# Expert stage of a two-block transformer: later blocks of sorted tokens gathered half by half during the expert passes, six places for weight slabs

## Chip, cores and metric

The kernel runs on one core of one Trainium2 chip. The metric is device time in microseconds (us) for one execution, the median of several runs. The engines are named as in the profile: PE (TensorE, matmuls), PEld (its weight loads), DVE (VectorE), ACT (ScalarE), POOL (GpSimd), SP (SyncE, which here only issues DMAs).

## What is computed

256 tokens of width 1024 pass through two blocks, all in float32. The first block has a mixer and then a mixture of experts; the second block has four layers of feed-forwards and mixers. The change lies in the mixture of experts alone. Each token is sent to one of 4 groups (the largest of 4 logits), and inside its group to 2 of 8 experts:

```python
grp_idx = jnp.argmax(grp_logits, axis=-1)
...
top_val, top_idx = lax.top_k(sel_logits, TOP_K_IN_GROUP)
w_k = jax.nn.softmax(top_val, axis=-1) * p_grp[:, None]
...
def expert_step(acc, ws):
    wg, wu, wd, gate_col = ws
    y = (jax.nn.silu(hf @ wg) * (hf @ wu)) @ wd
    return acc + gate_col[:, None] * y, None
```

There are 32 experts; `wg` and `wu` are 1024x256, `wd` is 256x1024.

## The kernel before

**Blocks and passes.** The kernel sorts the tokens by group into five blocks of 128 slots. Blocks 0, 1 and 2 belong to three groups; blocks 3 and 4 share the largest group. A *gather* of a block multiplies the tokens by a 0/1 mask on PE (`gather_pe`, L1635), in two halves of 512 columns; DVE scales and shifts each half (`block_dve`, L1812), ACT rounds it to its high part (`block_hi_act`, L1748) and DVE takes the low part (L1817). The experts are worked in 40 *passes*, one expert on one block each: passes 0 to 7 on block 0, 8 to 15 on block 1, 16 to 23 on block 2, then 8 experts on blocks 3 and 4 in turn (24 to 39).

**A pass on PE** (`moe_pe`) has three equal parts of 12 matmuls of 512 columns: gate and up over the first half of the width (`gate_up_pe`), the transposes of the hidden rows of the pass before (`turn_h_pe`, L1679), gate and up over the second half, and `down_pe` of the pass before. Every product of float32 values is made as three products of high and low parts (`three`, L262 to L264), so ACT and DVE have work for each pass too. ACT takes SiLU (L1762) and the high part of the turned hidden rows (L1755); DVE takes the product of gate and up (L1832) and the low part of the turned rows (L1822).

**Weight slabs.** The weights of one expert come as three slabs of 1 MB: (expert, 0) and (expert, 1) for gate and up, (expert, 2) for down. SP loads a slab in two DMAs (`moe_load`, L1578), ACT makes its high part (`moe_hi`, L1602), DVE its low part (`moe_lo`, L1608). Before the change four places hold raw slabs and four pairs of tiles the split ones; a load waits until DVE has split the slab four places earlier.

**Order.** Each engine works its own list strictly in the order that the functions `moe_pe`, `moe_act` and `moe_dve` write. On ACT and DVE a pass n is: the first slab of pass n+1, the turned rows of pass n-1, the second slab of pass n+1, the block of pass n (only before pass 4), SiLU or the product of pass n, and the down slab of pass n. Blocks are gathered in the order 0, 3, 4, 1, 2: two before the first pass, the others in passes 0, 1 and 2; the masks are turned in pass 3 (`turn_masks_pe`, L1653). The *chain of the token weights* (on DVE from L1845 to L1904, one exponential and a table load on ACT, `slot_weights_pe` L1644 on PE) stands behind the first two slabs.

**End of the stage.** The blocks' results are split (`y_hi_act` L1766, `y_lo_dve` L1836), brought back to token order on PE (`scatter_pe`, L1707), and added to the tokens on DVE (L1949, L1950). The two first slabs of the next feed-forward, `ff0a`, are loaded (L243) and split (L250, L255; `head_act`, `head_dve`) inside this stretch.

Of the kernel before, what the change touches and what calls it, by code (L numbers as in the profile page):

```python
# [152 lines left out]
RING = 4  # L153
# [10 lines left out]
def build(nc, a, out):  # L164
# [11 lines left out]
    with ctx:  # L176
        raw = [sb(f"raw{s}", [P, 2048]) for s in range(3)]
        whi = [sb(f"whi{s}", [P, 2048], F32R) for s in range(3)]
        wlo = [sb(f"wlo{s}", [P, 2048], F32R) for s in range(3)]
        x = sb("x", [P, NT, D])  # L180
        act_f = sb("act_f", [P, KD, T])
        act_hi = sb("act_hi", [P, KD, T], F32R)
        act_lo = sb("act_lo", [P, KD, T], F32R)
        h_hi = sb("h_hi", [P, 2, T], F32R)
# [25 lines left out]
        raw3 = arena[:, 2560:4608]  # L210
        psum = ctx.enter_context(nc.psum_tensor("psum", [P, 8, 512], F32))
# [1312 lines left out]
        moe_loaded = [S(f"moe_loaded{r}") for r in range(RING)]  # L1524

# [34 lines left out]
        def moe_load(sp):  # L1560
# [3 lines left out]
            for s, (e, part, pos, j) in enumerate(SLABS):  # L1564
                r = s % RING
# [14 lines left out]
        def slab_pair(ap, part):  # L1580

            return ap.rearrange("p (k g n) -> p g k n", g=2, k=4) if part < 2 else ap.rearrange("p (g k n) -> p g k n", g=2, k=4)
# [9 lines left out]
        def moe_hi(act, s):  # L1592
            r, part = s % RING, SLABS[s][1]
            act.wait_ge(moe_loaded[r], 32 * (s // RING + 1))
            if s >= RING:
                slab_free(act, s - RING)
            elif r < 3:
                act.wait_ge(slab_used[r], PLAN.base["ff0a"][r])
            else:
                for w in range(2):  # L1600
                    act.wait_ge(slab_used[w], PLAN.base["ff0a"][w])
            act.activation(slab_pair(moe_whi[r], part), moe_raw[r].rearrange("p (g k n) -> p g k n", g=2, k=4), ACT.Copy)\  # L1602
               .then_inc(S("moe_hi"), 1)

        def moe_lo(dve, s):
            r, part = s % RING, SLABS[s][1]
            dve.wait_ge(S("moe_hi"), s + 1)
            dve.tensor_tensor(slab_pair(moe_wlo[r], part), moe_raw[r].rearrange("p (g k n) -> p g k n", g=2, k=4),  # L1608
                              slab_pair(moe_whi[r], part).bitcast(F32), ALU.subtract).then_inc(S("moe_lo"), 1)
# [15 lines left out]
        def gather_pe(pe, q):  # L1625

            b = BLOCK_ORDER[q]
            pe.wait_ge(S("moe_mask"), q + 1)
            for half in range(2):
                if q >= 2:  # L1630
                    pe.wait_ge(S("moe_block_f"), 2 * (q - 2) + half + 1)
                for c in range(4):
                    k = 4 * half + c
                    for t in range(NT):
                        last = pe.matmul(gathered(q, half)[:, c * P:(c + 1) * P], xn(t)[:, k * P:(k + 1) * P], mask(t, b),  # L1635
                                         start=t == 0, stop=t == NT - 1)
                last.then_inc(S("moe_gathered"), 1)
# [18 lines left out]
        def gate_up_pe(pe, n, half):  # L1656
# [25 lines left out]
        def down_pe(pe, n):  # L1682
# [12 lines left out]
            hi, lo = (ap[s % RING].rearrange("p (j n) -> p j n", j=2) for ap in (moe_whi, moe_wlo))  # L1695
# [15 lines left out]
        def moe_pe(pe):  # L1711
            gather_pe(pe, 0)
            gather_pe(pe, 1)
            for n in range(N_PASS):
                gate_up_pe(pe, n, 0)
                if n:
                    turn_h_pe(pe, n - 1)
                if n < 3:
                    gather_pe(pe, n + 2)
                elif n == 3:  # L1720
                    turn_masks_pe(pe)
                gate_up_pe(pe, n, 1)
# [21 lines left out]
        def block_hi_act(act, q):  # L1744
            b = BLOCK_ORDER[q]
            for half in range(2):
                act.wait_ge(S("moe_block_f"), 2 * q + half + 1)
                act.activation(block_part(b, 0, half), mod_part(q, half), ACT.Copy).then_inc(S("moe_block_hi"), 1)  # L1748
# [19 lines left out]
        def moe_act(act):  # L1768
            act.wait_ge(S("group_diff"), 1)
            act.activation(gexp, gexp, ACT.Exp).then_inc(S("group_exp"), 1)  # L1770
            block_hi_act(act, 0)
            moe_hi(act, 0)
            moe_hi(act, 1)
            act.wait_ge(S("pair_diff"), 1)
            act.activation(pair_e, pair_e, ACT.Exp).then_inc(S("pair_exp"), 1)
            act.activation(warm, warm, ACT.Silu)
            for n, (e, _, _, b, first_of, _) in enumerate(PASSES):
# [28 lines left out]
        def block_dve(dve, q):  # L1806
            b = BLOCK_ORDER[q]
            for half in range(2):
                dve.wait_ge(S("moe_gathered"), 2 * q + half + 1)
                for c in range(4):  # L1810
                    k = 4 * half + c
                    last = dve.tensor_scalar(mod_part(q, half)[:, c * P:(c + 1) * P], gathered(q, half)[:, c * P:(c + 1) * P],  # L1812
                                             modc[:, 3, k:k + 1], modc[:, 2, k:k + 1], ALU.mult, ALU.add)
                last.then_inc(S("moe_block_f"), 1)
            for half in range(2):
                dve.wait_ge(S("moe_block_hi"), 2 * q + half + 1)
                dve.tensor_tensor(block_part(b, 1, half), mod_part(q, half), block_part(b, 0, half).bitcast(F32), ALU.subtract)\  # L1817
                   .then_inc(S("moe_block_lo"), 1)
# [20 lines left out]
        def router_dve(dve, done):  # L1839
# [64 lines left out]
            dve.tensor_tensor(oh1, oh1, oh2, ALU.add).then_inc(S("moe_weights"), 1)  # L1904
# [747 lines left out]
```

## Time and profile before

| what | value |
|---|---|
| median of 3 runs | 2955.35 us (2952.78 to 2956.75) |
| the profiled execution's own time | 2953.98 us |
| its span | 2952.2 us |
| PE busy / share of the chain that ended last | 94% / 82% |
| DVE, ACT busy | 54%, 42% |
| mean granted PE clock | 0.97 |

Of the profile's views three are used. The timeline has one row for an instruction or a run of equal ones: its start, how long it took, engine, line, operation, what it writes and reads, and in brackets how long its engine was idle before it and what ended that. The view by windows gives, for a stretch of time, the busy time of each engine, the granted PE clock and the traffic. The view of DMAs gives packets, MB and the time from issue to landing.

### The profile page before, as it was taken

The numbers are of one execution on the slowest core, as the hardware profiler recorded it, in microseconds if no ns is written. First come the engines' busy times: TensorE is split into PE (matmuls) and PEld (weight loads), VectorE is DVE, ScalarE is ACT, GpSimd is POOL, SyncE is SP. The second block draws the span as 40 slices with busy tenths as digits, with TensorE's granted clock in tenths as the row PEclk, the third lists the DMA queues.
The fourth block names the chain that finished last, engine by engine and source line by source line (L and its number), as shares of the span: only waits on it lengthen the run. The fifth ranks groups of instructions, "written<-read, shape, count | busy, mean of one in ns | idle before, by whom it ended". The sixth has DMA issues, their size and how long they took to land.

```text
span 2952.2 us, 44429 instructions
## 1 busy us (share of the span) xinstructions
PE 2787.2 (94%) x18450; PEld 2516.6 (85%) x18450; DVE 1601.5 (54%) x1579; ACT 1231.2 (42%) x1436; POOL 176.6 (6%) x278
## 2 busy tenths in 40 slices
PE   6778978999999999999999999999989999999999
PEld 5756877877789987998999998999879999996998
DVE  5793558885554535545456545445444454454544
ACT  3202236764343444434345434344444444345443
POOL 7400000000000000000000000000000000000000
PEclk8898989999999999999999999999989999999999
DMA  7342137995445542555545555554415555543453
GB/s 228 106 139 83 58 145 281 366 343 180 146 163 187 172 150 98 196 190 185 188 168 165 185 185 185 173 184 163 154 54 203 183 175 185 187 156 107 165 185 127
DMA packets 344256, 508.68 MB, mean 172 GB/s; under 512 B 9696, under 2 KB 290304, under 8 KB 344144
## 3 DMA queue, kind: packets, MB, share of 16 engines
q1 hardware_dynamic: 337776, 484.15, 48.1%
q0 software_dynamic: 5792, 20.78, 2.0%
q10 hardware_dynamic: 576, 2.20, 0.2%
q8 instruction: 78, 1.28, 0.2%
q14 instruction: 34, 0.28, 0.0%
HBM read 506.04 MB, written 1.05 MB: 172 GB/s over the span
## 4 chain that ended last, share of the span: by engine, by line
PE 82%; DVE 9%; ACT 3%; DMA 3%; issue 1%; POOL 1%; SPq 1%; DVEq 0%; POOLq 0%; ACTq 0%
PE psum L262 24%; PE psum L263 24%; PE psum L264 24%; DVE wlo L1608 1%; DMA raw<-in_w_up 1%; PE psum L914 1%; PE psum L2091 1%; DVE act_lo L431 1%; PE psum L2090 1%; ACT whi L1602 1%; DVE arena L1101 1%; PE psum L2092 1%; PE psum L2093 1%; DMA raw<-in_w_down 1%; DVE wlo L255 1%
## 5 line engine op out<-in xcount | busy, mean ns | idle before, releaser
L255 DVE TENSOR_TENSOR wlo<-raw,whi 128x2048 fp32r<-128x2048 f32 x331 | 761.0, 2300 | 613.1 <-ACT whi L250 613.1
L262 PE MATMUL psum<-act_hi,whi 128*128 128x256 f32 x3440 | 984.4, 286 | 33.2 <-DVE wlo L255 16.7
L263 PE MATMUL psum<-act_lo,whi 128*128 128x256 f32 x3440 | 981.1, 285 | 0.0
L264 PE MATMUL psum<-act_hi,wlo 128*128 128x256 f32 x3440 | 980.7, 285 | 0.0
L250 ACT ACTIVATE whi<-raw 128x2048 fp32r<-128x2048 f32 x331 | 631.9, 1909 | 388.6 <-PE psum L264 361.2
L262 PEld LDWEIGHTS psum<-act_hi,whi 128*128 128x128 f32 x3440 | 668.3, 194 | 41.9 <-issue 32.3
L263 PEld LDWEIGHTS psum<-act_lo,whi 128*128 128x128 f32 x3440 | 668.6, 194 | 3.0 <-issue 0.2
L264 PEld LDWEIGHTS psum<-act_hi,wlo 128*128 128x128 f32 x3440 | 668.0, 194 | 0.0
L262 PE MATMUL psum<-whi,h_hi 128*128 128x512 f32 x760 | 297.9, 392 | 3.4 <-DVE h_lo L1822 3.4
L263 PE MATMUL psum<-wlo,h_hi 128*128 128x512 f32 x760 | 297.1, 391 | 0.0
L264 PE MATMUL psum<-whi,h_lo 128*128 128x512 f32 x760 | 295.7, 389 | 0.0
L638 ACT ACTIVATE scratch<-psum 128x512 f32<-128x512 f32 x88 | 52.8, 600 | 343.8 <-PE psum L264 343.8
L1608 DVE TENSOR_TENSOR wlo<-raw,whi 128x2048 fp32r<-128x2048 f32 x72 | 164.8, 2291 | 35.2 <-ACT whi L1602 34.6
L262 PE MATMUL psum<-whi,act_hi 128*128 128x256 f32 x576 | 164.1, 285 | 11.6 <-DVE act_lo L478 7.2
L262 PEld LDWEIGHTS psum<-whi,h_hi 128*128 128x128 f32 x760 | 143.0, 188 | 33.9 <-DVE h_lo L1822 6.0
L671 DVE TENSOR_TENSOR scratch<-scratch,psum 128x512 f32<-128x512 f32 x88 | 60.5, 688 | 201.3 <-ACT scratch L638 201.3
L264 PEld LDWEIGHTS psum<-whi,h_lo 128*128 128x128 f32 x760 | 142.7, 188 | 30.7
L263 PEld LDWEIGHTS psum<-wlo,h_hi 128*128 128x128 f32 x760 | 143.0, 188 | 26.5
L264 PE MATMUL psum<-whi,act_lo 128*128 128x256 f32 x576 | 163.0, 283 | 0.0
L263 PE MATMUL psum<-wlo,act_hi 128*128 128x256 f32 x576 | 162.9, 283 | 0.0
L1602 ACT ACTIVATE whi<-raw 128x2048 fp32r<-128x2048 f32 x72 | 137.7, 1914 | 25.3 <-DMA raw<-in_w_up 14.8
L644 ACT ACTIVATE h_hi<-scratch 128x512 fp32r<-128x512 f32 x80 | 50.5, 631 | 215.6 <-PE psum L264 215.6
(481 smaller groups left out, 3303.0 us busy)
## 6 DMA issues: line engine op xcount, KB each, us to landing
raw<-in_ff_w_in SPq DMA_DIRECT2D x176, 1024.0 KB, 5.0
raw<-in_ff_w_out SPq DMA_DIRECT2D x88, 1024.0 KB, 4.9
raw<-in_w_gate SPq DMA_DIRECT2D x48, 512.0 KB, 4.9
raw<-in_w_up SPq DMA_DIRECT2D x48, 512.0 KB, 6.5
raw<-in_w_down SPq DMA_DIRECT2D x48, 512.0 KB, 5.7
raw<-in_a_w_qkv SPq DMA_DIRECT2D x24, 1024.0 KB, 5.1
raw<-in_w_ada SPq DMA_DIRECT2D x20, 1024.0 KB, 5.2
raw<-in_c_w_qkv SPq DMA_DIRECT2D x12, 1024.0 KB, 5.1
```

What stands on the lines that cost most here:

```text
L250: act.activation(whi[s][:], raw[s][:], ACT.Copy).then_inc(hi_ready[s], 1)
L255: dve.tensor_tensor(wlo[s][:], raw[s][:], whi[s][:].bitcast(F32), ALU.subtract).then_inc(lo_ready[s], 1)
L262: pe.matmul(out_ap, lhs[0], rhs[0], start=first, stop=False)
L263: pe.matmul(out_ap, lhs[0], rhs[1], start=False, stop=False)
L264: return pe.matmul(out_ap, lhs[1], rhs[0], start=False, stop=last)
L431: dve.tensor_tensor(act_piece(act_lo, piece), whole, act_piece(act_hi, piece).bitcast(F32), ALU.subtract)\
L638: act.activation(sil, psum[:, step_banks(i)[0], :], ACT.Silu).then_inc(S("sil"), 1)
L644: act.activation(h_hi[:].rearrange("p m t -> p (m t)"), h_raw, ACT.Copy).then_inc(S("h_hi"), 1)
L671: dve.tensor_tensor(h_raw, sil, psum[:, step_banks(i)[1], :], ALU.mult).then_inc(S("h_raw"), 1)
L914: last = pe.matmul(ada_bank(j), c_act[:, k:k + 1].to_broadcast([P, P]), slab[:, k, :], start=k == 0, stop=k == KD - 1)
L1602: act.activation(slab_pair(moe_whi[r], part), moe_raw[r].rearrange("p (g k n) -> p g k n", g=2, k=4), ACT.Copy)\
L1608: dve.tensor_tensor(slab_pair(moe_wlo[r], part), moe_raw[r].rearrange("p (g k n) -> p g k n", g=2, k=4), slab_pair(moe_whi[r], part).bitca ...
```

## The change

The blocks are gathered in the order 0 to 4. Before the first pass only block 0 is gathered. Each half of the others is gathered in a pass of its own (`BLOCK_AT`: passes 2, 4, 8, 10, 13, 15, 18, 20), and the masks are turned in pass 22. On ACT and DVE the work on such a half stands at the end of the pass, behind the down slab. The chain of the token weights moves ahead of the first block's low parts and of the first slabs on DVE, and ahead of the first block on ACT; `slot_weights_pe` stands before pass 0. There are six places for slabs in the same memory: a slab's low part overwrites its raw values, so a load now waits until PE has used the slab that held the place, and ACT's split waits for nothing but the load. The two slabs of `ff0a` are loaded when the last slabs in places 0 and 1 are used, and split on ACT behind the last block's result and behind `moe_down` 40, the last pass's down.

```diff
+N_PLACES = 6
...
+for _n, (_e, _, _, _, _, _) in enumerate(PASSES):
+    for _part in range(3):
+        _used_at[SLAB_OF[_e, _part]] = 4 * _n + (1, 3, 8)[_part]
+PLACE, BEFORE, USE = [], [], []
+for _s in range(N_SLABS):
+    _holders = {p: max((s for s in range(_s) if PLACE[s] == p), default=None) for p in range(N_PLACES)}
+    _p = min(range(N_PLACES), key=lambda p: -1 if _holders[p] is None else _used_at[_holders[p]])
+    PLACE.append(_p)
+    BEFORE.append(_holders[_p])
...
-        BLOCK_ORDER = (0, 3, 4, 1, 2)
+        BLOCK_ORDER = tuple(range(N_BLOCKS))
+        BLOCK_AT = {2: (1, 0), 4: (1, 1), 8: (2, 0), 10: (2, 1), 13: (3, 0), 15: (3, 1), 18: (4, 0), 20: (4, 1)}
+        TURN_AT = 22
...
-        moe_raw = [raw[0][:], raw[1][:], raw[2][:], raw3]
-        moe_whi = [whi[0][:], whi[1][:], whi[2][:], flat[1]]
-        moe_wlo = [wlo[0][:], wlo[1][:], wlo[2][:], flat[2]]
+        moe_whi = [whi[0][:], whi[1][:], whi[2][:], wlo[0][:], wlo[1][:], flat[1]]
+        moe_wlo = [raw0_r[:], raw1_r[:], raw2_r[:], wlo[2][:], raw3_r[:], flat[2]]
+        moe_raw = [raw[0][:], raw[1][:], raw[2][:], wlo2_f[:], raw3, act_lo_f[:]]
...
-                if s >= RING:
-                    sp.wait_ge(S("moe_lo"), s - RING + 1)
-                elif r < 3:
-                    sp.wait_ge(lo_ready[r], PLAN.base["ff0a"][r])
+                if BEFORE[s] is not None:
+                    slab_free(sp, BEFORE[s])
+                else:
+                    first_places(sp, r)
...
         def moe_pe(pe):
-            gather_pe(pe, 0)
-            gather_pe(pe, 1)
+            gather_pe(pe, 0, 0)
+            gather_pe(pe, 0, 1)
+            slot_weights_pe(pe)
             for n in range(N_PASS):
                 gate_up_pe(pe, n, 0)
                 if n:
                     turn_h_pe(pe, n - 1)
-                if n < 3:
-                    gather_pe(pe, n + 2)
-                elif n == 3:
+                if n in BLOCK_AT:
+                    gather_pe(pe, *BLOCK_AT[n])
+                elif n == TURN_AT:
                     turn_masks_pe(pe)
                 gate_up_pe(pe, n, 1)
                 if n:
                     down_pe(pe, n - 1)
-                else:
-                    slot_weights_pe(pe)
...
         def moe_act(act):
...
-                if n < 4:
-                    block_hi_act(act, n + 1)
-                if n == 3:
+                if n == TURN_AT:
...
                 silu_act(act, n)
                 if first_of:
                     moe_hi(act, SLAB_OF[e, 2])
+                if n in BLOCK_AT:
+                    block_hi_act(act, *BLOCK_AT[n])
             y_hi_act(act, 3)
             turned_hi_act(act, N_PASS - 1)
-            slab_free(act, N_SLABS - 4)
-            head_act(act, "ff0a", 0)
             y_hi_act(act, 4)
-            slab_free(act, N_SLABS - 3)
-            head_act(act, "ff0a", 1)
-            slab_free(act, N_SLABS - 1)
+            act.wait_ge(S("moe_down"), N_PASS)
+            head_act(act, "ff0a")
...
                 if first_of:
                     moe_lo(dve, SLAB_OF[e, 2])
+                if n in BLOCK_AT:
+                    block_dve(dve, *BLOCK_AT[n])
+                    block_lo_dve(dve, *BLOCK_AT[n])
             y_lo_dve(dve, 3)
             turned_lo_dve(dve, N_PASS - 1)
-            head_dve(dve, "ff0a", 0)
             y_lo_dve(dve, 4)
-            head_dve(dve, "ff0a", 1)
+            head_dve(dve, "ff0a")
...
             for j in range(2):
-                sp.wait_ge(S("moe_lo"), N_SLABS - 3 + j)
+                slab_free(sp, max(s for s in range(N_SLABS) if PLACE[s] == j))
                 cols_load(sp, "ff0a", lambda j: layer_ff(0, "ff1")[j](0), j)
-            sp.wait_ge(S("moe_lo"), N_SLABS - 1)
+            sp.wait_ge(S("moe_down"), N_PASS)
```

**ACT around a gathered block.** Of the kernel before, in passes 1 and 2 (`whi`, `act_hi` are high parts of slabs, `block4_r` the block, `scratch` SiLU, `h_hi` the turned rows):

```order
L1602 ACTIVATE whi1<-raw1 128x2x4x256
L1755 ACTIVATE h_hi<-psum 128x256
L1602 ACTIVATE whi2<-raw2 128x2x4x256
L1748 ACTIVATE block4_r_50<-act_f 128x512 x2
L1762 ACTIVATE scratch<-psum 128x256
L1602 ACTIVATE act_hi<-arena 128x2048
L1602 ACTIVATE whi0<-raw0 128x2x4x256
L1755 ACTIVATE h_hi<-psum 128x256
```

and of the change, in passes 2 and 3 (`wlo0`, `wlo1` now hold high parts too):

```order
L1624 ACTIVATE whi2<-raw2 128x2048
L1772 ACTIVATE h_hi<-psum 128x256
L1624 ACTIVATE wlo0<-wlo2_f_52 128x2048
L1779 ACTIVATE scratch<-psum 128x256
L1624 ACTIVATE wlo1<-arena 128x2048
L1765 ACTIVATE blocks_r_54<-act_f 128x512
L1624 ACTIVATE act_hi<-act_lo_f_53 128x2048
L1772 ACTIVATE h_hi<-psum 128x256
```

The block's high part has moved from ahead of SiLU to behind the down slab, directly ahead of the first slab of the pass after next and of the turned rows.

**DVE before the first pass.** Before (`diag` and `scratch` are masks, L1812 and L1817 the block, L1608 slabs, L1845 the first of the chain of the token weights):

```order
L1884 TENSOR_SCALAR diag<-arena,small 128x128 x2
L1884 TENSOR_SCALAR scratch<-arena,small 128x128 x4
L1812 TENSOR_SCALAR act_f<-psum,modc 128x128 x8
L1817 TENSOR_TENSOR blocks_r<-act_f,blocks_r 128x512 x2
L1608 TENSOR_TENSOR wlo<-raw,whi 128x2x4x256 x2
L1845 TENSOR_REDUCE small<-small 128x2
```

and of the change (L1912 to L1918 are the chain's last seven steps; its first twelve stand ahead of these rows):

```order
L1825 TENSOR_SCALAR act_f<-psum,modc 128x128 x4
L1912 TENSOR_SCALAR small<-small 128x2
L1913 RECIPROCAL small<-small 128x2
L1914 TENSOR_TENSOR small<-small 128x2
L1915 TENSOR_TENSOR small<-small 128x2
L1916 TENSOR_TENSOR small<-small 128x16
L1917 TENSOR_TENSOR small<-small 128x16
L1918 TENSOR_TENSOR small<-small 128x16
L1832 TENSOR_TENSOR blocks_r<-act_f,blocks_r 128x512 x2
L1629 TENSOR_TENSOR raw_r<-raw,whi 128x2048 x2
```

The whole chain has moved ahead of the first slab's low part.

**ACT at the end of the stage.** Before (`blocks_r`, `block4_r` are the results of blocks 3 and 4, L250 the two slabs of `ff0a`):

```order
L1766 ACTIVATE blocks_r_49<-psum 128x1024
L1755 ACTIVATE h_hi<-psum 128x256
L250 ACTIVATE whi0<-raw0 128x2048
L1766 ACTIVATE block4_r_50<-psum 128x1024
L250 ACTIVATE whi1<-raw1 128x2048
```

and of the change:

```order
L1783 ACTIVATE blocks_r_54<-psum 128x1024
L1772 ACTIVATE h_hi<-psum 128x256
L1783 ACTIVATE block4_r_55<-psum 128x1024
L276 ACTIVATE whi0<-raw0 128x2048
L276 ACTIVATE whi1<-raw1 128x2048
```

The first slab of `ff0a` has moved behind the last block's result; DVE's list changes in the same way.

## Rows read from the trace of the kernel before

**Rows 1.** Windows: stretch, length, busy us by engine, then PE clock, DMA share, GB/s

```profile
405.70:426.20 20.50, 17.27 (x127) 15.94 (x126) 12.41 (x35) 10.27 (x9) 0.00 (x0) 1.00 0.79 305
...
474.00:815.30 341.30, 332.56 (x1487) 268.00 (x1485) 235.44 (x171) 196.68 (x176) 4.33 (x6) 1.00 0.72 260
815.30:818.70 3.40, 2.95 (x13) 2.64 (x14) 2.95 (x5) 1.70 (x5) 1.31 (x3) 0.50 0.00 0
```

**Rows 2.** Timeline of PE: the turned hidden rows of passes 3, 4 and 39

```profile
481.47 0.38 PE L1679 MATMUL psum<-mats,scratch 128*128 128x128 f32 x2
...
490.06 0.38 PE L1679 MATMUL psum<-mats,scratch 128*128 128x128 f32 x2
...
795.49 0.38 PE L1679 MATMUL psum<-mats,scratch 128*128 128x128 f32 x2
```

**Rows 3.** Timeline of PE around the first pass

```profile
414.20 0.47 PE L262 MATMUL psum<-whi,blocks_r 128*128 128x512 f32 x1 [2.77 <-DVE wlo L1608]
...
417.08 3.73 PE L1635 MATMUL psum<-diag,arena 128*128 128x128 f32 x32
...
420.57 0.48 PE L262 MATMUL psum<-whi,blocks_r 128*128 128x512 f32 x1
```

**Rows 4.** Timeline of DVE from the masks to the end of the token weights' chain

```profile
403.14 0.87 DVE L1884 TENSOR_SCALAR scratch<-arena,small 128x128 f32<-128x128 f32 x4
406.11 1.37 DVE L1812 TENSOR_SCALAR act_f<-psum,modc 128x128 f32<-128x128 f32 x4 [2.10 <-PE psum L1635]
...
409.18 1.47 DVE L1817 TENSOR_TENSOR blocks_r<-act_f,blocks_r 128x512 fp32r<-128x512 f32 x2
411.76 2.29 DVE L1608 TENSOR_TENSOR wlo<-raw,whi 128x2048 fp32r<-128x2048 f32 x1 [1.11 <-ACT whi L1602]
...
416.63 0.16 DVE L1845 TENSOR_REDUCE small<-small 128x2 f32<-128x16 f32 x1
...
418.92 0.16 DVE L1893 TENSOR_TENSOR small<-small 128x2 f32<-128x2 f32 x1
...
419.42 0.17 DVE L1898 TENSOR_SCALAR small<-small 128x2 f32<-128x2 f32 x1
...
420.64 0.18 DVE L1904 TENSOR_TENSOR small<-small 128x16 f32<-128x16 f32 x1
```

**Rows 5.** Timeline of ACT: a block's high part, and SiLU in pass 4

```profile
409.30 0.63 ACT L1748 ACTIVATE blocks_r<-act_f 128x512 fp32r<-128x512 f32 x1 [1.16 <-DVE act_f L1812]
409.83 1.89 ACT L1602 ACTIVATE whi<-raw 128x2048 fp32r<-128x2048 f32 x1
...
484.69 0.38 ACT L1762 ACTIVATE scratch<-psum 128x256 f32<-128x256 f32 x1 [0.62 <-PE psum L264]
484.97 1.92 ACT L1602 ACTIVATE whi<-raw 128x2048 fp32r<-128x2048 f32 x1
```

**Rows 6.** View of DMAs, 404 to 424 us

```profile
DMA packets 1730, 6.32 MB, mean 316 GB/s; under 512 B 192, under 2 KB 192, under 8 KB 1728
```

**Rows 7.** Timeline of DVE at the end of the stage

```profile
802.93 2.29 DVE L255 TENSOR_TENSOR wlo<-raw,whi 128x2048 fp32r<-128x2048 f32 x1 [0.58 <-ACT whi L250]
805.14 1.22 DVE L1949 TENSOR_TENSOR arena<-psum,arena 128x1024 f32<-128x1024 f32 x1
```

**Rows 8.** Timeline of DVE: the low part of the turned hidden rows

```profile
452.60 0.42 DVE L1822 TENSOR_TENSOR h_lo<-psum,h_hi 128x256 fp32r<-128x256 f32 x1
```

**Rows 9.** Timeline of ACT at the end of the stage

```profile
800.07 1.03 ACT L1766 ACTIVATE block_r<-psum 128x1024 fp32r<-128x1024 f32 x1 [1.97 <-PE psum L264]
800.99 1.91 ACT L250 ACTIVATE whi<-raw 128x2048 fp32r<-128x2048 f32 x1
```

**Rows 10.** View of DMAs, 799 to 805 us: one issue, KB, us to landing

```profile
raw<-in_ff_w_in SPq DMA_DIRECT2D x1, 1024.0 KB, 4.9
```

**Rows 11.** Timeline of PE: matmuls of 256 columns in the feed-forward

```profile
820.34 0.28 PE L262 MATMUL psum<-act_hi,whi 128*128 128x256 f32 x1
820.46 0.28 PE L263 MATMUL psum<-act_lo,whi 128*128 128x256 f32 x1
```

More of the change, by code:

```diff
@@ L176, in build @@
     with ctx:
-        raw = [sb(f"raw{s}", [P, 2048]) for s in range(3)]
+        raw, raw_r = [], []
+        for s in range(3):
+            raw_at = (nc.sbuf_base + 31) // 32 * 32
+            raw.append(sb(f"raw{s}", [P, 2048]))
+            raw_r.append(nc.alloc_sbuf_tensor_at(f"raw{s}_r", [P, 2048], F32R, offset=raw_at))
+        raw0_r, raw1_r, raw2_r = raw_r
         whi = [sb(f"whi{s}", [P, 2048], F32R) for s in range(3)]
-        wlo = [sb(f"wlo{s}", [P, 2048], F32R) for s in range(3)]
+        wlo = [sb(f"wlo{s}", [P, 2048], F32R) for s in range(2)]
+        wlo2_at = (nc.sbuf_base + 31) // 32 * 32
+        wlo.append(sb("wlo2", [P, 2048], F32R))
+        wlo2_f = nc.alloc_sbuf_tensor_at("wlo2_f", [P, 2048], F32, offset=wlo2_at)
         x = sb("x", [P, NT, D])
@@ L1578, in moe_load, with first_places @@
                     sp.dma_start(to, src).then_inc(moe_loaded[r], 16)
-        def slab_pair(ap, part):
-            return ap.rearrange("p (k g n) -> p g k n", g=2, k=4) if part < 2 else ap.rearrange("p (g k n) -> p g k n", g=2, k=4)
+        def first_places(eng, r):
+            for w in ((0,), (1,), (2,), (0, 2), (1,), (0, 1))[r]:
+                eng.wait_ge(slab_used[w], PLAN.base["ff0a"][w])
         def slab_free(eng, s):
@@ L1592, in moe_hi @@
         def moe_hi(act, s):
[L1593 to L1598, printed above, removed]
-            else:
[L1600 to L1603, printed above, removed]
+            r = PLACE[s]
+            act.wait_ge(moe_loaded[r], 32 * (USE[s] + 1))
+            act.activation(moe_whi[r], moe_raw[r], ACT.Copy).then_inc(S("moe_hi"), 1)
         def moe_lo(dve, s):
-            r, part = s % RING, SLABS[s][1]
+            r = PLACE[s]
             dve.wait_ge(S("moe_hi"), s + 1)
-            dve.tensor_tensor(slab_pair(moe_wlo[r], part), moe_raw[r].rearrange("p (g k n) -> p g k n", g=2, k=4),
-                              slab_pair(moe_whi[r], part).bitcast(F32), ALU.subtract).then_inc(S("moe_lo"), 1)
+            dve.tensor_tensor(moe_wlo[r], moe_raw[r], moe_whi[r].bitcast(F32), ALU.subtract).then_inc(S("moe_lo"), 1)
         def router_pe(pe):
@@ L1623, in router_pe, with gather_pe @@
             pe.matmul(psum[:, 3, 136:144], mat("upto"), geq, start=True, stop=True).then_inc(S("moe_counts"), 1)
-        def gather_pe(pe, q):
+        def gather_pe(pe, q, half):
             b = BLOCK_ORDER[q]
             pe.wait_ge(S("moe_mask"), q + 1)
[L1629 to L1637, printed above, removed]
+            if q >= 2:
+                pe.wait_ge(S("moe_block_f"), 2 * (q - 2) + half + 1)
+            for c in range(4):
+                k = 4 * half + c
+                for t in range(NT):
+                    last = pe.matmul(gathered(q, half)[:, c * P:(c + 1) * P], xn(t)[:, k * P:(k + 1) * P], mask(t, b),
+                                     start=t == 0, stop=t == NT - 1)
+            last.then_inc(S("moe_gathered"), 1)
         def slot_weights_pe(pe):
@@ L1742, in moe_pe, with block_hi_act @@
                         last.then_inc(S("moe_y"), 1)
[L1744 to L1748, printed above, removed]
+        def block_hi_act(act, q, half):
+            act.wait_ge(S("moe_block_f"), 2 * q + half + 1)
+            act.activation(block_part(BLOCK_ORDER[q], 0, half), mod_part(q, half), ACT.Copy).then_inc(S("moe_block_hi"), 1)
         def turned_hi_act(act, n):
@@ L1796, in moe_act, with block_dve, block_lo_dve @@
                     moe_hi(act, SLAB_OF[e, 2])
+                if n in BLOCK_AT:
+                    block_hi_act(act, *BLOCK_AT[n])
             y_hi_act(act, 3)
             turned_hi_act(act, N_PASS - 1)
-            slab_free(act, N_SLABS - 4)
-            head_act(act, "ff0a", 0)
             y_hi_act(act, 4)
-            slab_free(act, N_SLABS - 3)
-            head_act(act, "ff0a", 1)
-            slab_free(act, N_SLABS - 1)
-        def block_dve(dve, q):
-            b = BLOCK_ORDER[q]
[L1808 to L1818, printed above, removed]
+            act.wait_ge(S("moe_down"), N_PASS)
+            head_act(act, "ff0a")
+        def block_dve(dve, q, half):
+            dve.wait_ge(S("moe_gathered"), 2 * q + half + 1)
+            for c in range(4):
+                k = 4 * half + c
+                last = dve.tensor_scalar(mod_part(q, half)[:, c * P:(c + 1) * P], gathered(q, half)[:, c * P:(c + 1) * P],
+                                         modc[:, 3, k:k + 1], modc[:, 2, k:k + 1], ALU.mult, ALU.add)
+            last.then_inc(S("moe_block_f"), 1)
+        def block_lo_dve(dve, q, half):
+            b = BLOCK_ORDER[q]
+            dve.wait_ge(S("moe_block_hi"), 2 * q + half + 1)
+            dve.tensor_tensor(block_part(b, 1, half), mod_part(q, half), block_part(b, 0, half).bitcast(F32), ALU.subtract)\
+               .then_inc(S("moe_block_lo"), 1)
         def turned_lo_dve(dve, n):
@@ L1896, in router_dve @@
             done(dve.reciprocal(gden, gden))
+            block_dve(dve, 0, 1)
             dve.wait_ge(S("pair_exp"), 1)
```

35 lines of the change are left out of this document (20 added, 15 removed).

## The prediction

> **What bounds the kernel now.** I read the profile from the whole to the place: first the chain that ended last (82% PE), then the expert stage by windows, then the timelines of its start, one steady pass and its end. From 474 to 815 us PE is busy for 332.6 of 341.3 us at the full clock [rows 1], so there a gain can come only from PE's own waits. A steady pass takes 490.06 - 481.47 = 8.59 us [rows 2]: three thirds of 12 matmuls, some 2.80 us each (the first third of all took 417.08 - 414.20 = 2.88 with a slow first matmul, [rows 3]), and the 0.19 us left for the transposes. The first matmul of the stage starts at 414.20 [rows 3]. Were every pass steady and nothing else on PE, the hidden rows of pass 39 would be turned at 414.2 + 8.4 + 39 x 8.59 = 757.6; they are turned at 795.49 [rows 2]. So the old kernel pays 37.9 us over that floor. 33.1 of them lie before pass 3 is turned (481.47 against 448.4), where three blocks are gathered and DVE is the late engine; the other 4.8 are scattered over passes 4 to 25 (314.0 us for 36 passes of 8.59). The question is what the new order pays over the same floor.
>
> **The start.** DVE sets the first matmul. The masks are done at 403.14 + 0.87 = 404.0. Now the chain of the token weights comes in between: its first twelve steps take 419.08 - 416.63 = 2.45 us, to 406.5; the first half of block 0 (gathered on PE by 406.1) 1.37, to 407.8; two steps 0.34; the second half 1.37, to 409.5; the last seven steps 1.40, to 410.9; the two low parts of the block 1.47, to 412.4; and from the start of a slab's low part to PE 2.44 us pass (411.76 to 414.20) [rows 3, 4]. First matmul 414.9: **0.7 us later**. ACT is ready earlier (409.5 + 0.53 + 1.93 = 412.0, [rows 5]). The slot weights' short matmuls have 4 us on PE (410.9 to 414.9) in which it has nothing else; without that cover they would cost their own length.
>
> **Pass 1.** Six slabs can now be requested at once, but in 404 to 424 us the old kernel already moved 6.32 MB, six slabs of 1.05 MB, with hardly a break [rows 6]; the sixth slab, the first of pass 2, cannot land much before 424. In pass 1 ACT and DVE split it ahead of the turned rows of pass 0: 424.0 + 1.93 + 2.21 + 0.57 = 428.7 [rows 5, 7, 8], where PE wants them at 414.9 + 8.4 + 0.19 + 2.80 = 426.3. **Wait 2.4 us.** (Bounds: 0, were the slab there earlier, to 2.4.)
>
> **The halves in the passes.** 32 gather matmuls take 420.57 - 417.08 = 3.49 us at full clock [rows 3], a half 1.75. Eight halves now stand in passes that have nothing to hide them behind: **14.0 us**. Turning the masks is ten transposes of the gather matmuls' size, 10 x 0.109 = **1.1 us**.
>
> **The new wait behind each half.** This term decides. In a gathering pass n ACT's list reads SiLU, split of the down slab, high part of the half, split of the first slab of pass n+2, turned rows of pass n. The half's high part waits for DVE, and DVE stands behind the low part of that same down slab. All is one chain from SiLU: SiLU 0.28, high part of the slab 1.93, low part 2.21, scaling the half 1.37, its high part 0.53, next slab 1.93 and 2.21, low part of the turned rows 0.42 and 0.15 to PE (as 414.05 to 414.20): 11.03 us [rows 3, 4, 5, 7, 8]. PE meanwhile has the down of pass n-1 and both gate and up parts of pass n+1: from SiLU to the turning is 490.06 - 484.69 = 5.37, then 0.19 and 2.80, together 8.36 [rows 2, 5]. So down of pass n waits 2.65 us, after each of the eight halves (no two stand in neighbouring passes): **21.2 us**. In pass 9 block 0's result is split on ACT inside this chain: 0.92 more [rows 9]. Bounds: 0 if something in the list ran ahead, 2.0 to 3.0 each as the handovers vary.
>
> **Pass 39 then turns at** 414.9 + 8.4 + 2.4 + 335.0 + 14.0 + 1.1 + 21.2 + 0.9 = 797.9, which is 2.4 us later than before. The 33 us of the start are gone, the old 4.8 too (longer passes ask for fewer slabs per us), and more than that comes back inside the passes.
>
> **The end.** The second slab of `ff0a` goes to place 1, whose last holder is the last expert's down slab, so its load waits for the last down. That ends at about 800.0, when ACT is released [rows 9]. Issue at 800.2, 4.9 us to landing [rows 10], 805.1; ACT 1.93, 807.0; DVE 2.29, 809.3. Behind it on DVE stands the first step that adds the experts' result to the tokens, before at 805.14 [rows 7]: **4.2 us later**, with the two norms and the whole feed-forward behind it. Before, the slab had been loaded long ahead and this step waited for its low part only. By a rule of the Trainium skill, page "DMA: Bandwidth & Descriptors", section "Anatomy of one DMA", a transfer costs about 2.0 us plus its bytes at 436 GB/s, 4.4 us for 1 MB; by that (fitted on another queue) the term would be 3.7. The row's 4.9 is used.
>
> **What I cost at nothing.** A low part written over its raw values: same sizes, and 2.29 us with either layout of the output [rows 4, 7]. Gate and up matmuls that read their 512 columns in two pieces of 256: no row shows such an operand; between 0 and the price of two matmuls of 256 columns, 0.24 against 0.233 us [rows 11], 24 x 40 x 0.007 = 6.7 us. I take 0, since it stays one instruction. PE's clock: PE idles 4 us longer before `ff0a`, where one stretch of 3.4 us at the lower level already stands [rows 1]; one more would cost half of it, 1.7. I take 0.
>
> **Sum.** +2.4 + 4.2 = +6.6 us. The profiled execution took 2953.98, so 2960.6; it lies 1.4 below the median of the runs, 2955.35, so in terms of medians **2962.0 us**. A difference of 0.2% is 5.9 us, about what a measurement of this kernel can tell from no change; the forecast lies just above it.
>
> **Rivals.**
> - *The wait behind a half is not there* (the other side). If ACT had the half's high part out of the way before the next slab's turn, the eight waits vanish: 2962.0 - 21.2 = **2940.8**. It decides from the point where the chain of 11.03 falls below 8.36. For it: ACT is busy only 42%, DVE 54%. Against: the order is fixed and the chain has no free piece. Chance 0.13.
> - *The tail is hidden*: the second slab arrives in time, or the step behind it is not on the path: 2962.0 - 4.2 = **2957.8**, no change. Against: the wait on the last down is in the code, and DVE works in order. Chance 0.13.
> - *Slabs come late.* A place is now blocked from load to PE's use, where before raw and split slabs had eight places in all. If the loads lag as before (4.8 us in passes 4 to 25) and the operand in two pieces costs part of its 6.7, the time is **2966 to 2972**. Against: with the halves 24 passes ask for 3.15 MB per some 10 us, under the 6.32 MB per 20 us of the start [rows 6]. Chance 0.14.
> - *The clock falls in the waits.* PE waited 2.77 us before the first pass with the clock at full [rows 1, 3]. If each new wait brought a stretch of 3.4 us at 1.2 GHz, each would cost 1.7 us: 8 x 1.7 = 13.6, **2975.6**. The Trainium skill, page "TensorE: Matmul & The Clock Gate", section "A second HAM failure mode", has a kernel whose frequent short idles made the clock swing; the first row speaks against it here. Chance 0.05.
> - The forecast itself: 0.55, with its own range 2956 to 2968.
>
> **How the numbers follow.** Slower by over 0.2% (above 2961.3): 0.32 of the forecast's 0.55, late slabs, clock: 0.51. Within 0.2%: the rest of the forecast and the hidden tail, 0.36. Faster: 0.13. The range is 2952 to 2972: the forecast, the hidden tail with waits of only 2.0 us (2957.8 - 5.2 = 2952.6) and late slabs, 0.82 together; the rival on the faster side and the clock are left out.
>
> **What would show it.** Right: passes 0 to 3 without DVE's long stretches, pass 3 turned near 456; eight idle stretches of PE of about 2.65 us released by DVE's low part of the turned rows (now L1837), one in the pass behind each half; ACT idle some 3.6 us ahead of each half's high part (now L1765); L1967 (was L1949) starting about 9.3 us after the last down. Wrong: passes behind a half at 8.6 us, idle time of PE released by DMAs or slabs, a first pass that starts well after 415, or a granted clock below full between 474 and 815.

## The result, and the profile after

The changed kernel takes 2975.55 us, the median of 5 runs (2973.88 to 2979.73); the kernel before took 2956.75 beside it. The ratio is **1.0066, with a 95% interval of 1.0055 to 1.0078**: slower by 19 us, where 6.6 were forecast.

The rest of the program differs a little from one profiled execution to the next (from the first step that adds the experts' result to the end of the span it took between 2144.5 and 2153.6 us in the ten kernels, which share the code there), so the stage is measured from its own events. DVE reads the router's result at 397.25 us before and at 395.01 after:

```profile
397.25 0.23 DVE L1852 COPY arena<-psum 128x72 f32<-128x72 f32 x1 [8.19 <-PE psum L1618]
```

```profile
395.01 0.23 DVE L1867 COPY arena<-psum 128x72 f32<-128x72 f32 x1 [8.20 <-PE psum L1638]
```

Counted from there, the hidden rows of pass 39 are turned 398.24 us later before and 413.02 after (+14.8), and from there to the first step that adds the experts' result it is 9.65 us before and 13.85 after (+4.2). Together that is +19.0, where the medians differ by 18.8.

PE's timeline of the changed kernel shows the shape of the passes, as [rows 2] did for the old one (L1699 is the turn of the hidden rows of passes 2, 3, 4, 5 and 39; L288 in between is a down that waits):

```profile
443.43 0.38 PE L1699 MATMUL psum<-mats,scratch 128*128 128x128 f32 x2
...
449.03 0.49 PE L288 MATMUL psum<-wlo,h_hi 128*128 128x512 f32 x1 [2.42 <-DVE h_lo L1837]
...
454.74 0.38 PE L1699 MATMUL psum<-mats,scratch 128*128 128x128 f32 x2
...
465.10 0.38 PE L1699 MATMUL psum<-mats,scratch 128*128 128x128 f32 x2
...
470.72 0.50 PE L288 MATMUL psum<-wlo,h_hi 128*128 128x512 f32 x1 [2.43 <-DVE h_lo L1837]
...
477.99 0.38 PE L1699 MATMUL psum<-mats,scratch 128*128 128x128 f32 x2
...
808.03 0.38 PE L1699 MATMUL psum<-mats,scratch 128*128 128x128 f32 x2
```

The early DVE-bound passes are gone: pass 3 is turned at 454.74, 59.7 us after the router's result against 84.2 before. A pass with a half (pass 4) takes 465.10 - 454.74 = 10.36 us, 1.77 over the steady 8.59. The pass behind a half waits for `h_lo`, DVE's low part of the turned rows. In pass 3 that costs 454.74 - 443.43 - 8.59 = 2.72 us. In pass 5 the idle time is the same 2.43 us, but the pass takes 12.89, which is 4.30 over a steady one. Seven of the eight passes behind a half are of this second kind. The view by windows tells why. In seven stretches the granted clock is 0.50 of the full one; each begins between 0.2 us before the end of such a wait and 1.3 us after it (three of them are shown; [rows 1] had none between 474 and 815 us):

```profile
471.80:475.20 3.40, 3.40 (x10) 2.62 (x9) 3.40 (x3) 2.27 (x2) 0.00 (x0) 0.50 0.42 146
512.70:516.10 3.40, 3.40 (x10) 2.62 (x9) 3.40 (x3) 2.60 (x2) 0.00 (x0) 0.50 0.25 100
...
645.80:649.30 3.50, 3.50 (x10) 2.69 (x9) 3.50 (x3) 2.76 (x2) 0.00 (x0) 0.51 0.95 372
```

PE's timeline in the first of them: the matmuls start every 0.23 us up to 471.76, then every 0.41 to 0.43, until 475.16:

```profile
471.53 0.42 PE L288 MATMUL psum<-wlo,h_hi 128*128 128x512 f32 x1
471.76 0.61 PE L289 MATMUL psum<-raw_r,h_hi 128*128 128x512 f32 x1
472.17 0.63 PE L290 MATMUL psum<-wlo,h_lo 128*128 128x512 f32 x1
...
475.16 0.42 PE L288 MATMUL psum<-act_hi,blocks_r 128*128 128x512 f32 x1
```

The wait itself is the chain of the prediction. ACT in passes 4 and 5 (SiLU, the down slab, the half, the next slab, the turned rows):

```profile
459.75 0.38 ACT L1779 ACTIVATE scratch<-psum 128x256 f32<-128x256 f32 x1 [2.41 <-PE psum L290]
460.02 1.91 ACT L1624 ACTIVATE wlo<-arena 128x2048 fp32r<-128x2048 f32 x1
465.57 0.63 ACT L1765 ACTIVATE blocks_r<-act_f 128x512 fp32r<-128x512 f32 x1 [3.64 <-DVE act_f L1825]
466.11 1.90 ACT L1624 ACTIVATE act_hi<-act_lo_f 128x2048 fp32r<-128x2048 f32 x1
467.91 0.36 ACT L1772 ACTIVATE h_hi<-psum 128x256 fp32r<-128x256 f32 x1
```

and DVE (the down slab's low part, the half's scaling and low part, the next slab, the turned rows):

```profile
461.96 2.29 DVE L1629 TENSOR_TENSOR raw_r<-arena,wlo 128x2048 fp32r<-128x2048 f32 x1 [1.32 <-ACT wlo L1624]
464.18 1.36 DVE L1825 TENSOR_SCALAR act_f<-psum,modc 128x128 f32<-128x128 f32 x4
466.23 0.69 DVE L1832 TENSOR_TENSOR blocks_r<-act_f,blocks_r 128x512 fp32r<-128x512 f32 x1 [0.70 <-ACT blocks_r L1765]
468.04 2.29 DVE L1629 TENSOR_TENSOR act_lo<-act_lo_f,act_hi 128x2048 fp32r<-128x2048 f32 x1 [1.11 <-ACT act_hi L1624]
470.25 0.42 DVE L1837 TENSOR_TENSOR h_lo<-psum,h_hi 128x256 fp32r<-128x256 f32 x1
```

From SiLU at 459.75 to the low part of the turned rows being done at 470.67 pass 10.92 us. ACT idles 3.64 us for DVE's scaling, which waits behind the low part of a slab that PE needs only 6 us later (that low part is done at 464.25, and the down that reads it starts at 470.72). At the end of the stage ([rows 7, 9] before), ACT and then DVE read

```profile
813.52 1.91 ACT L276 ACTIVATE whi<-raw 128x2048 fp32r<-128x2048 f32 x1
817.72 1.91 ACT L276 ACTIVATE whi<-raw 128x2048 fp32r<-128x2048 f32 x1 [2.29 <-DMA raw<-in_ff_w_in]
```

```profile
819.66 2.29 DVE L281 TENSOR_TENSOR wlo<-raw,whi 128x2048 fp32r<-128x2048 f32 x1 [1.91 <-ACT whi L276]
821.88 1.22 DVE L1967 TENSOR_TENSOR arena<-psum,arena 128x1024 f32<-128x1024 f32 x1
```

The second slab of the next feed-forward is now waited for on both, and the adding step L1967 starts behind it. The view of DMAs, 812 to 818.5 us, has that slab's load, 5.1 us from issue to landing:

```profile
raw<-in_ff_w_in SPq DMA_DIRECT2D x2, 1024.0 KB, 5.1
```

### The profile page after: what moved, and what is told of

The parts are those of the page before. It is cut to its first block, busy times and chain, and to the rows that moved or that the text cites. A ratio compares the mean times of both kernels' runs of the same rounds, so it can differ in the third digit from the quotient of the medians.

```text
span 2973.7 us, 44337 instructions
## 1 busy us (share of the span) xinstructions
PE 2799.8 (94%) x18450; PEld 2526.0 (85%) x18450; DVE 1602.7 (54%) x1579; ACT 1226.8 (41%) x1436; POOL 177.3 (6%) x278
## 4 chain that ended last, share of the span: by engine, by line
PE 85%; DVE 9%; ACT 3%; issue 1%; POOL 1%; DMA 1%; DVEq 0%; POOLq 0%; ACTq 0%
PE psum L288 25%; PE psum L289 24%; PE psum L290 24%; PE psum L940 2%; PE psum L2109 1%; DVE act_lo L457 1%; DVE raw_r L1629 1%; PE psum L2108 1%; PE psum L2110 1%; PE psum L2111 1%; DVE arena L1127 1%; DVE wlo L281 1%; PE psum L2141 1%; PE psum L2122 1%; POOL small L371 1%
## 5 line engine op out<-in xcount | busy, mean ns | idle before, releaser
L281 DVE TENSOR_TENSOR wlo<-raw,whi 128x2048 fp32r<-128x2048 f32 x331 | 762.4, 2304 | 618.9 <-ACT whi L276 618.9
L288 PE MATMUL psum<-act_hi,whi 128*128 128x256 f32 x3440 | 985.2, 286 | 32.5 <-DVE act_lo L457 15.1
L276 ACT ACTIVATE whi<-raw 128x2048 fp32r<-128x2048 f32 x331 | 631.9, 1909 | 395.6 <-PE psum L290 365.5
L288 PEld LDWEIGHTS psum<-act_hi,whi 128*128 128x128 f32 x3440 | 669.1, 195 | 41.2 <-issue 29.4
L288 PE MATMUL psum<-whi,h_hi 128*128 128x512 f32 x752 | 295.4, 393 | 4.8 <-DVE h_lo L1837 4.8
L289 PE MATMUL psum<-wlo,h_hi 128*128 128x512 f32 x640 | 249.9, 391 | 0.0
L288 PE MATMUL psum<-whi,act_hi 128*128 128x256 f32 x576 | 164.9, 286 | 11.6 <-DVE act_lo L504 7.2
L288 PEld LDWEIGHTS psum<-whi,h_hi 128*128 128x128 f32 x752 | 142.2, 189 | 33.7 <-DVE h_lo L1837 5.8
L289 PEld LDWEIGHTS psum<-wlo,h_hi 128*128 128x128 f32 x640 | 120.5, 188 | 22.0
L379 POOL TENSOR_SCALAR small<-small 128x1 f32<-128x1 f32 x52 | 21.5, 414 | 1909.1 <-ACT scratch L576 1596.0
L1629 DVE TENSOR_TENSOR raw_r<-raw,whi 128x2048 fp32r<-128x2048 f32 x49 | 111.6, 2289 | 27.0 <-ACT whi L1624 26.9
```

What stands on the lines that cost most here:

```text
L276: act.activation(whi[s][:], raw[s][:], ACT.Copy).then_inc(hi_ready[s], 1)
L281: dve.tensor_tensor(wlo[s][:], raw[s][:], whi[s][:].bitcast(F32), ALU.subtract).then_inc(lo_ready[s], 1)
L288: pe.matmul(out_ap, lhs[0], rhs[0], start=first, stop=False)
L289: pe.matmul(out_ap, lhs[0], rhs[1], start=False, stop=False)
L1629: dve.tensor_tensor(moe_wlo[r], moe_raw[r], moe_whi[r].bitcast(F32), ALU.subtract).then_inc(S("moe_lo"), 1)
```

## The experiments

All were timed in 5 or more rounds. Each ratio is to the runs of the kernel before that were timed beside that kernel; their median was 2956.75 us beside the changed kernel, 2956.47 beside e1, e2, e3 and p1, and 2955.33 beside the other four. In the table "turned" is the time from DVE's reading of the router's result to the turn of pass 39, "end" from there to the adding step, both from the timelines; "falls" are stretches of the lower clock in passes 1 to 39.

| kernel | median us | ratio to before, 95% interval | turned | end | falls |
|---|---|---|---|---|---|
| before | 2956.75 | | 398.24 | 9.65 | 1 |
| changed | 2975.55 | 1.0066 [1.0055, 1.0078] | 413.02 | 13.85 | 7 |
| scaling first (e1) | 2944.09 | 0.9959 [0.9944, 0.9974] | 381.09 | 13.79 | 0 |
| clock kept, 20 (e2) | 2977.89 | 1.0077 [1.0063, 1.0091] | 415.49 | 13.78 | 0 |
| clock kept, 10 (e2b) | 2962.42 | 1.0024 [1.0014, 1.0033] | 403.79 | 13.78 | 0 |
| end early (e3) | 2971.64 | 1.0056 [1.0041, 1.0070] | 410.83 | 9.65 | 5 |
| four places (p1) | 2967.63 | 1.0038 [1.0025, 1.0051] | 415.27 | 9.64 | 7 |
| four places, scaling first (p2) | 2941.39 | 0.9950 [0.9934, 0.9967] | 383.21 | 9.65 | 0 |
| scaling first, end early (e4) | 2938.82 | 0.9940 [0.9923, 0.9957] | 381.95 | 9.65 | 0 |
| the same, and the start (e5) | 2936.26 | 0.9935 [0.9920, 0.9951] | 380.44 | 9.65 | 0 |

**e1, the wait's cause.** Two lines of DVE's list change places:

```diff
                 h_dve(dve, n)
+                if n in BLOCK_AT:
+                    block_dve(dve, *BLOCK_AT[n])
                 if first_of:
                     moe_lo(dve, SLAB_OF[e, 2])
                 if n in BLOCK_AT:
-                    block_dve(dve, *BLOCK_AT[n])
                     block_lo_dve(dve, *BLOCK_AT[n])
```

> The changed kernel with one swap on DVE: in a gathering pass the scaling of the half stands ahead of the down slab's low part instead of behind it, the half's low part stays behind it. Theory A (ACT's list is held by the half's high part, which waits behind that slab on DVE): the chain from SiLU to the turned rows loses 2.2 us of low part and the 1.4 of scaling, falls below the 8.4 us that PE has, and the eight waits go: passes 3, 5, 9, 11, 14, 16, 19, 21 take 8.6 to 8.8 us instead of 11.3 to 13.8, the seven stretches at the lower clock go with them, sum some -33 us: 2942 to 2946. Theory B (a place is blocked too long and the slabs are late): the swap changes nothing, 2973 to 2978, passes as in the changed kernel.

Measured 2944.09, 31 us under the changed kernel, as theory A had it; theory B falls as the cause of the eight waits. DVE's timeline around pass 2 and 3:

```profile
440.42 1.36 DVE L1825 TENSOR_SCALAR act_f<-psum,modc 128x128 f32<-128x128 f32 x4
441.83 2.29 DVE L1629 TENSOR_TENSOR raw_r<-arena,wlo 128x2048 fp32r<-128x2048 f32 x1
444.04 0.69 DVE L1832 TENSOR_TENSOR blocks_r<-act_f,blocks_r 128x512 fp32r<-128x512 f32 x1
444.64 2.29 DVE L1629 TENSOR_TENSOR act_lo<-act_lo_f,act_hi 128x2048 fp32r<-128x2048 f32 x1
446.85 0.42 DVE L1837 TENSOR_TENSOR h_lo<-psum,h_hi 128x256 fp32r<-128x256 f32 x1
```

No row names a releaser any more: DVE runs through. Windows 470 to 650 us of this kernel have PE busy for 179.4 of 180 us at the full clock, where the changed kernel had 163.9 and 0.93 (first e1's line, then that of the changed kernel):

```profile
470.00:650.00 180.00, 179.42 (x845) 146.07 (x844) 155.50 (x128) 126.73 (x107) 0.54 (x1) 1.00 0.92 332
```

```profile
470.00:650.00 180.00, 163.90 (x717) 131.68 (x718) 140.19 (x118) 108.24 (x92) 0.54 (x1) 0.93 0.83 290
```

Seven of the eight passes behind a half now take 8.57 to 8.63 us. Pass 9 took 9.36, over the expected 8.6 to 8.8: block 0's result is still split inside its chain. Of the other passes, 6 took 8.95 and 12 took 8.73; in pass 6 ACT had waited 1.72 us for a slab's DMA just ahead of the turned rows of pass 5. So with the eight waits gone, slabs that land late begin to show, at some tenths of a us. What the swap leaves of the half is its gather, 1.78 us.

**e2 and e2b, the price of the clock alone.** The waits stay, PE is kept busy in them (`keep_clock` issues 128-column float32 matmuls that nothing reads):

```diff
                 gate_up_pe(pe, n, 1)
+                if n - 1 in BLOCK_AT:
+                    keep_clock(pe, 2 + 2 * ((BLOCK_AT[n - 1][0] + 1) % 2), 20)
                 if n:
                     down_pe(pe, n - 1)
```

> The changed kernel with 20 idle 128-column matmuls on PE put into each of the eight waits, ahead of the down that waits; they write to a free bank and nothing reads them. The waits themselves stay. Theory A (PE's idle time of 2.4 us in the waits makes the clock fall): the seven falls between 470 and 650 us vanish, passes 5, 11, 14, 16, 19, 21 take 11.3 instead of 12.85 us, sum -10.7: 2963 to 2967. Rival (the clock falls for the gathers' short matmuls or by itself): passes stay at 12.85, 2974 to 2978.

Measured 2977.89: a miss, by my own sizing. The falls did vanish, but all eight passes behind a half took 13.0 to 13.1 us: 20 of these matmuls take 4.5 us, longer than the waits of 2.7 that they were to fit into. So the run shows that the falls go when PE has work in the waits, and nothing of their price. With 10 in place of 20 (e2b):

> As the run with 20 idle matmuls, with 10. The first had removed every fall of the clock, but its matmuls took 4.5 us of each wait of 2.7 (0.23 us each, both halves of a float32 product counted), so its time told nothing of the price. 10 take 2.3 us and fit into the wait. Theory A (idle time in the waits makes the clock fall, each fall costs 1.54 us): no fall from 470 to 820 us, passes 3, 5, 11, 14, 16, 19, 21 at 11.3 to 11.4, 963 in place of the 975 of the changed kernel's 2975: 2962 to 2967. Rival (the falls cost nothing that the waits don't already cover): 2973 to 2978.

Measured 2962.42, in the range of theory A. PE's timeline and the same window as above:

```profile
451.43 2.39 PE L413 MATMUL psum<-mats 128*128 128x128 f32 x20
```

```profile
470.00:650.00 180.00, 177.79 (x905) 147.70 (x903) 146.10 (x123) 115.14 (x98) 0.54 (x1) 1.00 0.87 307
```

The ten matmuls (20 records) take 2.39 us, the length of the wait. Six of the seven passes that had a fall now take 11.25 to 11.31 us in place of 12.75 to 12.90, pass 9 12.22 in place of 13.78: some 1.5 us per fall, 10.7 over the seven. "Turned" went from 413.02 to 403.79, although PE's first matmul of the stage came 1.5 us later in this execution. The eight waits themselves are still there; e1 had removed both.

**e3, the end.** The last slab goes to another place, and the lists at the end are those of before:

```diff
+    if _s == N_SLABS - 1:
+        _p = 5
     PLACE.append(_p)
...
+            head_act(act, "ff0a", 0)
             y_hi_act(act, 4)
-            act.wait_ge(S("moe_down"), N_PASS)
-            head_act(act, "ff0a")
+            head_act(act, "ff0a", 1)
```

> The changed kernel with the last slab in place 5 instead of place 1, so that the second slab of the next feed-forward is loaded some 25 us earlier, and with ACT's and DVE's lists at the end as in the kernel before. Theory A (the load behind the last down holds DVE): the first step that adds the experts' result starts 9.65 us after pass 39 is turned, as before, instead of 13.85: -4.2, 2970 to 2973. Rival (the end is hidden, the 4.2 lie elsewhere): 2974 to 2978.

Measured 2971.64; the end takes 9.65 us as before the change. DVE's timeline there:

```profile
811.39 2.29 DVE L283 TENSOR_TENSOR wlo<-raw,whi 128x2048 fp32r<-128x2048 f32 x1 [1.38 <-ACT whi L278]
814.39 1.22 DVE L1853 TENSOR_TENSOR block_r<-psum,block_r 128x1024 fp32r<-128x1024 f32 x1 [0.70 <-ACT block_r L1785]
816.19 2.29 DVE L283 TENSOR_TENSOR wlo<-raw,whi 128x2048 fp32r<-128x2048 f32 x1 [0.58 <-ACT whi L278]
818.40 1.22 DVE L1970 TENSOR_TENSOR arena<-psum,arena 128x1024 f32<-128x1024 f32 x1
```

The first slab's low part is back ahead of the last block's, and the second waits for ACT alone. The run changes the slab's place and the lists together and does not tell their shares. In this execution passes 11 and 14 had the wait without a fall (11.31 and 11.25 us): five falls in place of seven. So the 3.9 us between the medians can't be put down to the end alone; the end's own 4.2 is read from the timelines.

**p1 and p2, the places.** The old kernel with its four raw and four split places and its end, and only the new order of the blocks and of the token weights' chain; p2 with e1's swap as well.

> The kernel before with its four raw and four split places and its end kept, and only the new order: block 0 first, the halves in passes 2 to 20, the masks in pass 22, the token weights' chain ahead. Theory A (waits come from the order of ACT's and DVE's lists, not from the places): the passes behind a half take 11.3 to 12.9 us here too, the end is that of before (9.65 us), sum 2969 to 2974. Theory B (six places make the slabs late): the passes behind a half go at 8.6 to 9.5 us and the time falls below 2955.

> Four raw and four split places and the old end, the new order of blocks, and the swap on DVE. If the six places carry nothing (theory A): the waits go here too, and only the 2 us of pass 25 stay, 2941 to 2944. If six places are needed once the waits are gone (slabs late with four): passes 5 to 22 lose 0.5 us or more each, 2948 or more.

p1 took 2967.63, a little under theory A's range. Its passes up to 24 are those of the changed kernel within 0.05 us (pass 3 11.30, passes 5, 11, 14, 16, 19 and 21 12.78 to 12.90, pass 9 13.76, seven falls): the waits come from the order, not from the places. Against the changed kernel its "turned" is 2.25 later and its end 4.21 shorter, which makes 2.0 us; the other 6 of the 8 us between the medians are not in the stage's rows, and no run shows what they are. p2's median is 2941.39, in theory A's range, and what is left to six places is pass 25, where the first two passes on one expert meet. PE's turns of passes 24 and 25 in p2:

```profile
648.64 0.38 PE L1680 MATMUL psum<-mats,scratch 128*128 128x128 f32 x2
659.18 0.38 PE L1680 MATMUL psum<-mats,scratch 128*128 128x128 f32 x2
```

The step from 648.64 to 659.18, 10.54 us, stands where six places take 8.60. So six places give 2 us in pass 25. As the change laid them out, with its lists at the end, they cost 4.2 at the end.

**e4, swap and end together.**

> The swap on DVE and the early load of the next feed-forward together. If the wait and the end are separate terms they add: 2944.1 - 4.2 = 2939 to 2941, the stage's end 9.65 us after pass 39 is turned, no pass over 10.4 us. If the faster passes only moved a wait into the end: 2943 to 2946.

Measured 2938.82, just under the range; the end takes 9.65 us, no pass over 10.4, and "turned" is within 0.9 us of e1's. By the timelines the two terms add; the intervals of the two totals overlap. Late slabs show here too: pass 7 took 9.32 us, 0.7 over a steady one, with ACT waiting 1.67, 0.40 and 0.58 us for three slabs' DMAs in a row ahead of the turned rows. With four places (p2) pass 7 took 8.57, so of the 2 us of pass 25 six places give some back: "turned" is 381.95 here and 383.21 in p2.

**e5, the start too.**

```diff
+                if n == 1:
+                    turned_hi_act(act, 0)
                 if fresh:
                     moe_hi(act, SLAB_OF[PASSES[n + 1][0], 0])
-                if n:
+                if n > 1:
                     turned_hi_act(act, n - 1)
...
             gather_pe(pe, 0, 1)
+            keep_clock(pe, 5, 10)
             slot_weights_pe(pe)
+            keep_clock(pe, 5, 5)
```

(and the same on DVE with the low part).

> The swap, the early load, and two edits at the start: in pass 1 ACT and DVE take the turned rows of pass 0 before the first slab of pass 2, and 15 idle matmuls keep PE busy around the slot weights. If pass 1's wait of 1.6 us comes from the sixth slab ahead of the turned rows, pass 1 takes 8.6 us instead of 10.2; if the clock's stretch at the lower level before the first pass (6.8 us) comes from PE's idle time there, the first third runs at 0.233 us per matmul and pass 0 is turned some 2 us earlier: 2936 to 2938. If both are covered by the slabs' landing, no gain over the run without them, 2939 to 2941.

Measured 2936.26, the fastest kernel of the study, 19 us under the one before (2955.33 beside it). Its interval overlaps that of e4, so the gain over e4 is not settled by the totals. By the timeline one edit worked and one did not. Pass 1 takes 8.6 us in place of 10.2 (pass 3 pays 0.4 of it back). The stretch at the lower clock before the first pass stayed, though PE had no idle time over 0.7 us in the 10 us ahead of it (a wait of 2.73 us ended at 403.98):

```profile
409.18 2.40 PE L415 MATMUL psum<-mats 128*128 128x128 f32 x20
412.19 1.95 PE L1665 MATMUL psum<-small,scratch 128*128 128x8 f32 x16 [0.61 <-DVE small L1924]
413.99 0.96 PE L1665 MATMUL psum<-small,diag 128*128 128x8 f32 x4
414.81 2.48 PE L415 MATMUL psum<-mats 128*128 128x128 f32 x10
```

```profile
414.00:420.80 6.80, 6.80 (x25) 6.03 (x25) 5.09 (x4) 4.21 (x3) 0.00 (x0) 0.50 1.02 390
```

and the five idle matmuls behind the slot weights, run at the lower clock, made the first real one about 1 us later (18.21 us after the router's result against 17.28 in e4).

## Why the prediction was wrong

The direction was right and the time was not: +6.6 forecast, +19 measured, above the range. By its steps:

- **The step that failed is PE's clock in the new waits: the sum has no term for it, and it stands only as the rival "The clock falls in the waits", with a chance of 0.05.** The clock falls at seven of the eight. Each fall halves the clock for 3.4 us and costs 1.5, 10.7 us in all; e2b takes the falls away with the waits left in place. The rival's own working (8 x 1.7 = 13.6) was near; that its total, 2975.6, meets the measured one is luck, since it is made of eight falls at too high a price and has nothing for the later turn of pass 0. I dismissed the rival on one row, the 2.77 us of idle time before the first pass with no fall behind it [rows 1, 3]. That row was true and proved too little: in the changed kernel pass 3 has the same idle time as pass 5, without a fall. And the trace before the change held the other case as well, in two stretches that [rows 1] leaves out:

```profile
426.20:433.00 6.80, 4.64 (x11) 3.68 (x12) 6.80 (x11) 0.63 (x1) 0.00 (x0) 0.50 0.50 152
...
463.80:474.00 10.20, 3.82 (x14) 3.52 (x15) 7.61 (x13) 3.14 (x5) 0.54 (x1) 0.50 0.95 333
```

Both stretches of the lower clock begin inside a wait of PE, the first 0.5 us into one of 2.62 us, the second 3.7 us into one of 10.13:

```profile
428.36 0.80 PE L262 MATMUL psum<-whi,blocks_r 128*128 128x512 f32 x1 [2.62 <-DVE wlo L1608]
...
470.18 1.97 PE L1653 MATMUL psum<-mats,scratch 128*128 128x128 f32 x8 [10.13 <-DVE act_f L1812]
```

So of two waits of about 2.7 us that began at the full clock, one had a fall, though no run shows whether it was the wait that brought it. The page that I named beside the rival, the Trainium skill's "TensorE: Matmul & The Clock Gate", section "A second HAM failure mode", tells of a kernel whose frequent short idles between groups of matmuls made the clock swing; seven falls here agree with it.

- "I take 0" for the clock before `ff0a` was near. PE waited there for 9.96 us in place of 5.76 and the stretch at the lower clock was 10.2 us long in place of 3.4, but the next split on DVE (L281, before L255) came 22.97 us after the adding step, against 22.81 before.
- The wait behind each half: forecast 2.65 (11.03 - 8.36 is 2.67, 0.2 us more over the eight), measured 2.72 in pass 3 and 2.7 in e2b. Its cause, the place of the half in ACT's and DVE's lists, is what e1 removes. No run gives late slabs a part in these waits; they cost up to 0.7 us in a pass once the waits are gone (e1, e4).
- The halves: 1.75 forecast, 1.77 to 1.81 measured. Block 0's result in pass 9: 0.92 forecast, 12.22 - 11.30 = 0.92 in e2b.
- The end: 4.2 forecast, 4.2 measured, and e3 gives it back whole, by the place and the lists together. The slab took 5.1 us to land (4.9 in [rows 10]).
- The start: the first matmul was forecast 0.7 us later and came 0.1 later. Pass 0 was turned 27.8 us after the router's result, where the forecast of 423.3 meant 26.1: the first pass ran in a stretch of the lower clock that I had not placed there, so the clock was missed here too. Pass 1 waited 1.6 in place of 2.4; e5, which takes the sixth slab behind the turned rows, removes that wait.
- What I costed at nothing and was nothing: a low part written over raw values (2.29 us still), and operands read in two pieces (passes 23 to 38 of 8.55 to 8.61 us; the steady ones before took 8.57 to 8.60).

Of the 12.4 us between the forecast and the measured turn of pass 39 the falls are 10.7; the start (+1.8 in pass 0, -0.8 in pass 1) and eight waits and halves a little longer than reckoned make up the rest.

## What to carry to other kernels

Work that is moved out of a slow start into a steady loop has to be placed by every engine's list, not by PE's alone: here one slab's low part, which nobody needed yet, stood ahead of a scaling that three engines waited for, and swapping two lines turned +19 us into -12. A wait of PE in a loop is to be priced at its length and, as a second case with a real chance, at its length and a stretch of the lower clock. Where one row speaks against a rival, look through the same view for rows that speak for it. When places are dealt out by a rule, look at the last ones dealt: they decide when the next stage's loads may start.

## What the runs showed of the hardware

Idle time of PE of the same length, 2.4 us, was followed by a fall of the clock in six of seven passes of the changed kernel and in four of seven in e3, with the same kinds of instructions around it; pass 9, with 3.3 us, had a fall in both. In the old kernel an idle time of 2.77 us brought none, and a fall began 0.5 us into one of 2.62 us. Whether it falls was not told from the program here. A stretch of the lower clock also began in e5 with no idle time of PE over 0.7 us in the 10 us before it. In the old kernel (at 426.2 us), in the changed one (410.3) and in e5 (414.0) it came during the slot weights' matmuls of 8 columns or within 1 us behind them. That these narrow matmuls bring it was not tried by itself, and in the first two kernels a wait of PE of 2.6 to 2.8 us stood beside them as well.
